# Two transformer blocks on one core: the keys of branch D scaled by VectorE instead of GpSimd, and head roots and norm weights applied in one operation per head

## The chip, the cores and the metric

The kernel runs on one core of a Trainium2 chip. The metric is the device time of one execution in microseconds (us), the median of several runs. Its matrix products run on TensorE (PE), elementwise work and reductions on VectorE (DVE), activations and copies out of PSUM on ScalarE (ACT), small root computations and some table loads on GpSimd (POOL), and the weight loads are issued from SyncE (SP). The engines run side by side and meet at semaphores.

## The reference, cut to what matters

Two blocks follow each other on 256 tokens of width 2048, with 256 context tokens in the first. The change lies in the first block alone, in the norm of the heads of its four attention branches:

```python
def rms_norm(x, g):
    xf = x.astype(jnp.float32)
    y = xf * lax.rsqrt(jnp.mean(xf * xf, axis=-1, keepdims=True) + EPS)
    return (y * g.astype(jnp.float32)).astype(x.dtype)

def first_block(...):
    ...
    h_x = rms_norm(x, norm_g[l]) * (1 + sc_x) + sh_x
    h_c = rms_norm(hc, norm_g[l]) * (1 + sc_c) + sh_c
    px = split_cols(h_x @ w_in[l])
    pc = split_cols(h_c @ w_in[l])
    oa, oa_c = mixer_a(...)      # 4 query heads, 2 key heads of 128; q, k: rms_norm, rope
    ob, ob_c = mixer_b(...)      # 4 and 4 heads of 128; rms_norm, no rope, a bias on the scores
    oc, oc_c = mixer_c(...)      # 4 and 2 heads of 128; rms_norm, rope, window mask and sink
    od, od_c = mixer_d(...)      # 4 and 4 heads of 192 (128 + 64 with rope)
    x = x + gt_x * (jnp.concatenate([oa, ob, oc, od], axis=-1) @ w_out[l])
```

In branch D the keys come from a latent: `ckv @ w_uk` gives 128 columns of each of the four heads, the shared 64 rope columns are put behind them, then `rms_norm(..., k_g)` over the 192 columns, then the rope on the last 64 (latent tokens only). All data is float32; a product is made of three passes over high and low parts.

## The kernel before, in words

Every engine has its program written out by hand; order on an engine is the order of the code, and semaphores join the engines. Nothing is planned at build time.

A weight tile of 128 x 1024 comes into a ring of four (`raw`), ScalarE copies its high part (`whi`, L670), VectorE subtracts to get the low part (`wlo`, L1079), and TensorE multiplies (L1765), some 2.7 us a tile. The stages of the first block are: the modulation; `in1` (15 jobs of 8 tiles, the product with `w_in`); the attention of branch A; a short stage for the latents of D (`kv`); the attention of B, C and D one after the other; and the product with `w_out`. The second block follows.

Head norms have three steps. VectorE (or, for the keys of D, ScalarE at L856, four squares in each of the units 0 to 3 of B) sums squares into columns of the small tile ST. `roots` on GpSimd (L567, L570) makes one over the root in place. Then `scale_heads` on VectorE multiplies the heads of a part with the roots, broadcast along each head (L1154), and with the norm weights, broadcast over the heads (L1157), 768 or 1024 columns at a time. The parts of A, B and C are scaled during `in1`, eight to twelve tiles after their job (`later_in1`), between the `wlo` of two tiles. A part is one block of 128 tokens; the last two parts of a branch are context tokens in the tile `pc`.

In D the two query parts are scaled by VectorE in the attention of B, at its units 5 and 7 (`heads_d1`). The four key parts `kd(0)` to `kd(3)`, 4 heads x 192 columns each, are scaled by GpSimd right after it has made the roots of D (L618 to L624), a multiplication with the roots and one with the weights for each, and it then counts `kd_scaled`. VectorE applies the ropes of D: query part 0 at unit 6 of B, and in C at unit 0 (query part 1), 3 and 4 (key parts 0 and 1, behind a wait for `kd_scaled`).

The attention of a branch has 8 units (4 heads x 2 token blocks). For each unit TensorE makes the scores (L1928, and L1930 in D), VectorE adds a mask (L1274, B and C), takes the maximum (L1275) and its negative (L1278, or L1280 and L1281 with the sink in C), ScalarE takes the exponential (L763), TensorE transposes the probabilities (L1878), ScalarE copies them, TensorE multiplies with the values (L1939), and VectorE divides and gates (`output1`: L1286 in C, L1287, L1304), counted in `o_done`. VectorE's order in `attend1` is: scores of unit u + 2, output of unit u - 1, then the side work of unit u. TensorE's order is: transposes of u, scores of u + 2, values of u - 1. Ahead of a branch TensorE transposes its heads (L1870). The values of unit u wait for the output of unit u - 2.

## Time and profile before

| what | before |
|---|---|
| median of 3 runs | 2368.04 us (2367.92 to 2368.23) |
| the profiled execution's own time | 2368.59 us |
| span of the profile | 2366.8 us |
| PE busy | 2253.2 us (95%) |
| VectorE busy | 1397.2 us (59%) |
| ScalarE busy | 989.5 us (42%) |
| GpSimd busy | 110.8 us (5%) |
| mean granted TensorE clock | 0.981 |

The span runs from the first to the last instruction of the profiled execution, and 1.8 us of its own time lie around it. In the profile's pages a busy PE is one with a matmul in it; a row of a timeline gives start, duration, engine, line, operation, output<-inputs and their count, and in brackets how long the engine sat idle before it and for whom. Durations of successive rows of one engine overlap by some 0.08 us, so the distance of two starts is what an instruction costs its queue. The granted clock is given as a share of full speed: 1.00 is 2.4 GHz, 0.50 is 1.2 GHz.

### The profile page before, as it was taken

Reading aid. Unit: us, or ns where it says so; the run is one execution under the profiler, and the core shown is the slowest. Engines: PE = TensorE matmul, PEld = TensorE weight load, DVE = VectorE, ACT = ScalarE, POOL = GpSimd, SP = SyncE. Lnnn points to the kernel's source line nnn. Section 1 sums busy time; section 2 is a strip of 40 time slices with the busy share of each in tenths; the row PEclk is TensorE's granted clock in tenths of the full one; section 3 lists DMA queues with packets and bytes.
Section 4 is the critical chain, followed back from the end, with each engine's and each line's share of the span. In section 5 each row is a group of like instructions: output and inputs, shape, how many; then the busy total and the mean of one; then the engine's idle time right before and its main releaser. Section 6 shows DMA issues by size and latency. Waiting matters only on the chain.

```text
span 2366.8 us, 33302 instructions
## 1 busy us (share of the span) xinstructions
PE 2253.2 (95%) x13134; PEld 1927.9 (81%) x13134; DVE 1397.2 (59%) x1955; ACT 989.5 (42%) x1413; POOL 110.8 (5%) x106
## 2 busy tenths in 40 slices
PE   5899999998799899999989999999999999999998
PEld 1387888996568788998759888899999999788877
DVE  1357565634745577676566544667767776544465
ACT  1333232334544444444456544444444443344453
POOL 1000000002300021000000000000000000000000
PEclk8999999999899999999989999999999999999999
DMA  9975565543025466556400466556565665666554
GB/s 367 348 217 167 186 213 169 152 128 93 1 71 187 138 187 192 175 183 199 142 1 1 147 202 195 149 174 186 178 194 169 185 184 165 205 194 192 194 165 164
DMA packets 209084, 399.86 MB, mean 169 GB/s; under 512 B 15257, under 2 KB 23965, under 8 KB 208012
## 3 DMA queue, kind: packets, MB, share of 16 engines
q1 hardware_dynamic: 205520, 386.71, 51.9%
q0 software_dynamic: 2160, 7.20, 1.3%
q10 hardware_dynamic: 1292, 4.41, 0.5%
q8 instruction: 77, 1.26, 0.2%
q14 instruction: 35, 0.29, 0.0%
HBM read 395.25 MB, written 3.01 MB: 168 GB/s over the span
## 4 chain that ended last, share of the span: by engine, by line
PE 86%; DVE 6%; DMA 4%; ACT 2%; issue 1%; POOL 1%; SPq 0%; DVEq 0%; ACTq 0%
PE bank L1765 51%; PE bank L1776 27%; DMA ada_ring<-in_w_ada 4%; PE bank L1878 1%; PE bank L2046 1%; PE bank L1939 1%; PE bank L1861 1%; PE bank L1928 1%; PE bank L2059 1%; DVE wlo L1079 1%; PE bank L1870 0%; PE bank L1930 0%; POOL st L570 0%; PE bank L1905 0%; ACT kt L677 0%
## 5 line engine op out<-in xcount | busy, mean ns | idle before, releaser
L1079 DVE TENSOR_TENSOR wlo<-raw,whi 128x1024 fp32r<-128x1024 f32 (+2 forms) x649 | 773.5, 1204 | 584.7 <-ACT whi L670 570.3
L670 ACT ACTIVATE whi<-raw 128x1024 fp32r<-128x1024 f32 (+2 forms) x649 | 669.6, 1045 | 858.8 <-PE bank L1765 413.2
L1765 PE MATMUL bank<-whi,xl 128*128 128x512 f32 (+2 forms) x1904 | 734.0, 386 | 20.1 <-DVE wlo L1079 10.0
L1765 PE MATMUL bank<-whi,xh 128*128 128x512 f32 (+2 forms) x1904 | 728.4, 383 | 0.0
L1765 PE MATMUL bank<-wlo,xh 128*128 128x512 f32 (+2 forms) x1904 | 728.2, 382 | 0.0
L1776 PE MATMUL bank<-xl,whi 128*128 128x256 f32 x1792 | 507.9, 283 | 0.3 <-DVE xl L1128 0.3
L1776 PE MATMUL bank<-xh,wlo 128*128 128x256 f32 x1792 | 507.3, 283 | 0.0
L1776 PE MATMUL bank<-xh,whi 128*128 128x256 f32 x1792 | 507.2, 283 | 0.0
L1765 PEld LDWEIGHTS bank<-whi,xl 128*128 128x128 f32 x1904 | 359.1, 189 | 93.9 <-DVE wlo L1079 12.5
L1765 PEld LDWEIGHTS bank<-wlo,xh 128*128 128x128 f32 x1904 | 359.2, 189 | 68.7
L1765 PEld LDWEIGHTS bank<-whi,xh 128*128 128x128 f32 x1904 | 359.3, 189 | 65.7
L1776 PEld LDWEIGHTS bank<-xl,whi 128*128 128x128 f32 x1792 | 344.3, 192 | 0.7 <-DVE xl L1128 0.7
L1776 PEld LDWEIGHTS bank<-xh,whi 128*128 128x128 f32 x1792 | 344.2, 192 | 0.0
L1776 PEld LDWEIGHTS bank<-xh,wlo 128*128 128x128 f32 x1792 | 344.2, 192 | 0.0
L1905 PE MATMUL bank<-ada_ring,ct_wide 128*32 128x512 f32 x256 | 65.1, 672 | 18.4 <-DMA ada_ring<-in_w_ada 16.8
L763 ACT ACTIVATE probs<-bank,st 128x512 f32<-128x512 f32 (+2 forms) x96 | 48.2, 508 | 69.1 <-DVE st L1281 41.6
L1275 DVE TENSOR_REDUCE st<-bank 128x1 f32<-128x512 f32 (+2 forms) x56 | 38.7, 691 | 60.5 <-PE bank L2046 24.9
L677 ACT ACTIVATE px<-bank 128x512 f32<-128x512 f32 (+2 forms) x36 | 18.3, 563 | 98.7 <-PE bank L1765 98.7
L1905 PEld LDWEIGHTS bank<-ada_ring,ct_wide 128*32 128x32 f32 x256 | 9.5, 115 | 60.3 <-DMA ada_ring<-in_w_ada 49.7
L1878 PE MATMUL bank<-ident,probs 128*128 128x128 f32 x224 | 37.3, 293 | 20.7 <-ACT st L767 15.5
L567 POOL TENSOR_SCALAR st<-st 128x16 f32<-128x16 f32 (+4 forms) x13 | 11.5, 883 | 895.6 <-ACT tmp L995 307.8
L1878 PEld LDWEIGHTS bank<-ident,probs 128*128 128x128 f32 x224 | 27.8, 155 | 29.6 <-ACT st L767 18.2
(310 smaller groups left out, 1570.5 us busy)
## 6 DMA issues: line engine op xcount, KB each, us to landing
raw<-in_w_in SPq DMA_DIRECT2D x216, 512.0 KB, 4.4
raw<-in_w_up SPq DMA_DIRECT2D x176, 512.0 KB, 3.7
raw<-in_w_out SPq DMA_DIRECT2D x96, 512.0 KB, 4.6
raw<-in_w_down SPq DMA_DIRECT2D x88, 512.0 KB, 4.8
ada_ring<-in_w_ada SPq DMA_DIRECT2D x64, 512.0 KB, 11.6
gate_w<-in_w_ada SPq DMA_DIRECT2D x32, 512.0 KB, 3.9
raw<-in_w_ple_gate SPq DMA_DIRECT2D x32, 512.0 KB, 4.9
raw<-in_w_in SPq DMA_DIRECT2D x16, 384.0 KB, 3.3
```

What stands on the lines that cost most here:

```text
L670: nc.scalar.activation(whi[:, slot, 0:size], raw[:, slot, 0:size], ACT.Copy).then_inc(hi_ready, 1)
L763: ins = nc.scalar.activation(buf[:, u % 2, i * width:(i + 1) * width], bank[u % 2][:, i * width:(i + 1) * width], ACT.Exp, bias=NM[:, u % ...
L1079: tt_(wlo[:, slot, 0:size], raw[:, slot, 0:size], whi[:, slot, 0:size].bitcast(F32), ALU.subtract).then_inc(lo_ready, 1)
L1275: own(nc.vector.tensor_reduce(MX[:, u % 4, 0:nh], bank[u % 2][:, :].rearrange("p (h k) -> p h k", h=nh), AX, ALU.max))
L1765: ins = mm(b4[tt][:, 0:width], x[:, o:o + P], w, start=k == 0 and i == 0, stop=k == last and i == 2)
L1776: ins = mm(b4[f][:, 0:256], w[:, slot, o:o + P], x[:, k * 256:(k + 1) * 256], start=k == 0 and i == 0, stop=k == last and i == 2)
L1861: ins = nc.tensor.transpose(round_bank(r)[:, i * P:(i + 1) * P], src, ID[:, :])
L1878: ins = nc.tensor.transpose(bank[2 + u % 2][:, i * P:(i + 1) * P], buf[:, u % 2, i * P:(i + 1) * P], ID[:, :])
L1905: ins = mm(ada_bank(j)[q:q + 32, :], CT32[:, k, :], ADA[:, slot, c * W:(c + 1) * W], start=k < 4, stop=k >= KD - 4)
L1928: ins = mm(bank[u % 2][:, :], QT[:, h, t * P:(t + 1) * P], KT[:, j, :], start=True, stop=m != "D")
L1939: ins = mm(bank[4 + u % 2][:, 0:P], PT[:, u % 2, blk * P:(blk + 1) * P], value1(m, h, blk), start=blk == 0, stop=blk == 3)
L2046: ins = mm(bank[u % 2][:, i * w:(i + 1) * w], QT2[:, h // 2, t * P:(t + 1) * P], KT2[:, h // 4, h % 2, 0:w], start=False, stop=True)
```

## The change: what it does

GpSimd's eight multiplications go, with its counting of `kd_scaled` and VectorE's wait for it. `scale_heads` no longer makes two passes over a part, but one instruction per head, `(x * root) * weights`, with the root as a scalar for each partition, and this in all branches. The key parts of D are scaled by VectorE in the attention of C: parts 2 and 3 at its unit 1, parts 4 and 5 at its unit 2.

```diff
@@ GpSimd @@
             roots(SSQ["D"], 24, 192)
-            g.wait_ge(rstd, 6)
-            for tt in range(4):
-                col = SSQ["D"] + 8 + 4 * tt
-                own(nc.gpsimd.tensor_tensor(kd(tt), kd(tt), ST[:, col:col + 4].rearrange(
-                    "p (h d) -> p h d", d=1).to_broadcast([P, 4, 192]), ALU.mult))
-                nc.gpsimd.tensor_tensor(kd(tt), kd(tt), G1D[:, 192:384].rearrange(
-                    "p (h d) -> p h d", h=1).to_broadcast([P, 4, 192]), ALU.mult).then_inc(kd_scaled, 1)
             g.wait_ge(o_done, 32)
@@ VectorE, scale_heads @@
-                own(tt_(src, src, per_head(col, src.shape[1], src.shape[2]), ALU.mult))
                 h = 0
                 for n, gain in gains:
-                    ins = tt_(src[:, h:h + n, :], src[:, h:h + n, :], over_heads(gain, n), ALU.mult)
+                    for k in range(h, h + n):
+                        ins = stt(src[:, k, :], src[:, k, :], ST[:, col + k:col + k + 1], gain, ALU.mult, ALU.mult)
                     h += n
                 own(ins)
@@ VectorE, heads_d2 (side work of the attention of C) @@
                 if k == 0:
                     head_rope("D", 1)
+                if k in (1, 2):
+                    head_scale("D", 2 * k)
+                    head_scale("D", 2 * k + 1)
                 if k in (3, 4):
-                    dve.wait_ge(kd_scaled, 4)
                     head_rope("D", k - 1)
```

Two places show how VectorE's order moves. The first is in `in1`, where the second query and key part and then the two context parts of A are scaled between tiles (`px` and `pc` are the projections, `st` holds the roots, `gains_qk` the weights, `wlo` is the low part of a tile). Before:

```order
L1079 TENSOR_TENSOR wlo<-raw,whi 128x1024
L1154 TENSOR_TENSOR px<-px,st 128x768
L1157 TENSOR_TENSOR px<-px,gains_qk 128x512
L1157 TENSOR_TENSOR px<-px,gains_qk 128x256
...
L1154 TENSOR_TENSOR pc<-pc,st 128x256
L1157 TENSOR_TENSOR pc<-pc,gains_qk 128x256
L1154 TENSOR_TENSOR pc<-pc,st 128x256
L1157 TENSOR_TENSOR pc<-pc,gains_qk 128x256
L1079 TENSOR_TENSOR wlo<-raw,whi 128x1024
```

And now (the change has eight lines fewer ahead of these):

```order
L1149 SCALAR_TENSOR_TENSOR px<-px,st,gains_qk 128x128 x6
L1071 TENSOR_TENSOR wlo<-raw,whi 128x1024
...
L1071 TENSOR_TENSOR wlo<-raw,whi 128x1024
L1149 SCALAR_TENSOR_TENSOR pc<-pc,st,gains_qk 128x128 x4
L1071 TENSOR_TENSOR wlo<-raw,whi 128x1024
```

Each part is passed over once, in pieces of 128 columns, and what stands between the parts is as it was.

The second place is VectorE in the attention of C, from the output of its unit 0 to the scores of its unit 4 (`o` is the branches' output, `cmask` the window mask). Before:

```order
L1304 SCALAR_TENSOR_TENSOR o_83<-bank,st,px 128x128
L1274 TENSOR_TENSOR bank<-bank,cmask 128x128
L1275 TENSOR_REDUCE st<-bank 128x1
L1280 SCALAR_TENSOR_TENSOR st<-st,sink_93 128x1
L1281 TENSOR_TENSOR st<-st,sink_93 128x1
L1286 TENSOR_TENSOR st<-st 128x1
L1287 RECIPROCAL st<-st 128x1
L1304 SCALAR_TENSOR_TENSOR o_83<-bank,st,px 128x128
L1274 TENSOR_TENSOR bank<-bank,cmask 128x128
```

And now:

```order
L1296 SCALAR_TENSOR_TENSOR o_83<-bank,st,px 128x128
L1149 SCALAR_TENSOR_TENSOR px<-px,st,gains_qk_d 128x192 x8
L1266 TENSOR_TENSOR bank<-bank,cmask 128x128
L1267 TENSOR_REDUCE st<-bank 128x1
L1272 SCALAR_TENSOR_TENSOR st<-st,sink_93 128x1
L1273 TENSOR_TENSOR st<-st,sink_93 128x1
L1278 TENSOR_TENSOR st<-st 128x1
L1279 RECIPROCAL st<-st 128x1
L1296 SCALAR_TENSOR_TENSOR o_83<-bank,st,px 128x128
L1149 SCALAR_TENSOR_TENSOR px<-px,st,gains_qk_d 128x192 x8
L1266 TENSOR_TENSOR bank<-bank,cmask 128x128
```

Sixteen instructions of 128 x 192 are new here, ahead of the scores of the units 3 and 4 of C.

## Rows read from the trace of the kernel before

**Rows 1.** The page, part 1: busy time, share of the span, instructions

```profile
PE 2253.2 (95%) x13134; PEld 1927.9 (81%) x13134; DVE 1397.2 (59%) x1955; ACT 989.5 (42%) x1413; POOL 110.8 (5%) x106
```

**Rows 2.** Timeline of PE, attention of B's end, C and D's start

```profile
620.66 0.68 PE L1939 MATMUL bank<-pc,probs_t 128*128 128x128 f32 x4 [2.06 <-DVE o L1304]
...
624.74 1.98 PE L1928 MATMUL bank<-kt,qt 128*128 128x512 f32 x4 [0.69 <-ACT kt L677]
634.38 1.12 PE L1878 MATMUL bank<-ident,probs 128*128 128x128 f32 x4 [7.66 <-ACT st L767]
...
640.73 0.60 PE L1878 MATMUL bank<-ident,probs 128*128 128x128 f32 x4
...
653.80 1.12 PE L1878 MATMUL bank<-ident,probs 128*128 128x128 f32 x4 [1.91 <-ACT st L767]
```

**Rows 3.** Windows: us, PE, PEld, DVE, ACT, POOL busy (count), PEclk, DMA, GB/s

```profile
300.00:400.00 100.00, 100.00 (x443) 82.78 (x442) 55.98 (x59) 32.52 (x36) 0.00 (x0) 1.00 0.61 203
...
634.00:637.00 3.00, 2.62 (x7) 1.48 (x7) 0.68 (x3) 1.69 (x7) 0.00 (x0) 0.50 0.00 0
...
654.00:658.00 4.00, 4.00 (x23) 4.00 (x23) 2.92 (x9) 0.84 (x2) 0.00 (x0) 0.60 0.01 2
```

**Rows 4.** Timeline of POOL: roots of D, first and last of eight multiplications

```profile
612.61 4.19 POOL L570 TENSOR_TENSOR st<-st 128x24 f32<-128x24 f32 x1
616.88 2.24 POOL L621 TENSOR_TENSOR px<-px,st 128x768 f32<-128x768 f32 x1
...
630.79 2.40 POOL L623 TENSOR_TENSOR px<-px,gains_qk_d 128x768 f32<-128x768 f32 x1
```

**Rows 5.** Timeline of DVE, end of the attention of B

```profile
617.82 2.11 DVE L1157 TENSOR_TENSOR px<-px,gains_qk_d 128x768 f32<-128x768 f32 x1
...
620.16 0.35 DVE L1304 SCALAR_TENSOR_TENSOR o<-bank,st,px 128x128 f32<-128x128 f32 x1
620.43 1.31 DVE L1167 TENSOR_TENSOR rope_tmp<-px,rope_tab_d 128x128 f32<-128x128 f32 x1
...
632.02 0.29 DVE L1274 TENSOR_TENSOR bank<-bank,cmask 128x128 f32<-128x128 f32 x1
```

**Rows 6.** Timeline of DVE, attention of C

```profile
637.24 0.30 DVE L1274 TENSOR_TENSOR bank<-bank,cmask 128x128 f32<-128x128 f32 x1 [2.49 <-PE bank L1928]
...
638.58 0.29 DVE L1167 TENSOR_TENSOR rope_tmp<-px,rope_tab_d 128x128 f32<-128x128 f32 x1
...
640.03 0.30 DVE L1274 TENSOR_TENSOR bank<-bank,cmask 128x128 f32<-128x128 f32 x1
...
642.23 0.30 DVE L1274 TENSOR_TENSOR bank<-bank,cmask 128x128 f32<-128x128 f32 x1
...
644.46 0.29 DVE L1274 TENSOR_TENSOR bank<-bank,cmask 128x128 f32<-128x128 f32 x1
...
646.44 0.28 DVE L1167 TENSOR_TENSOR rope_tmp<-px,rope_tab_d 128x128 f32<-128x128 f32 x1
```

**Rows 7.** Timeline of DVE in in1, the parts of A

```profile
206.36 0.95 DVE L1154 TENSOR_TENSOR px<-px,st 128x768 f32<-128x768 f32 x1
...
208.41 1.22 DVE L1079 TENSOR_TENSOR wlo<-raw,whi 128x1024 fp32r<-128x1024 f32 x1
...
213.75 0.42 DVE L1154 TENSOR_TENSOR pc<-pc,st 128x256 f32<-128x256 f32 x1
...
214.67 0.43 DVE L1154 TENSOR_TENSOR pc<-pc,st 128x256 f32<-128x256 f32 x1
```

**Rows 8.** Timeline of PE in in1, waits for a low part

```profile
213.89 0.50 PE L1765 MATMUL bank<-whi,xl 128*128 128x512 f32 x1 [1.18 <-DVE wlo L1079]
...
220.10 0.50 PE L1765 MATMUL bank<-whi,xl 128*128 128x512 f32 x1
```

**Rows 9.** Groups of VectorE instructions by shape, scalar by partition: count, busy, mean ns

```profile
L1225 DVE SCALAR_TENSOR_TENSOR gate_acc<-gate_w,st,gate_acc 128x512 f32<-128x512 f32 x60 | 44.9, 749 | 1.1
...
L1517 DVE SCALAR_TENSOR_TENSOR conv_tmp<-xbc,cols,conv_tmp 128x255 f32<-128x255 f32 x24 | 10.6, 482 | 0.4
```

More of the change, by code:

```diff
@@ L296, in build @@
         dt_rows, dt_t = sem("dt_rows"), sem("dt_transposed")
-        kd_scaled = sem("kd_scaled")
         s_dq = sem("d_query_squares")
```

## The prediction

> **What bounds the kernel now.** I read the page first. TensorE holds a matmul in 95% of the span, VectorE works in 59%, GpSimd in 5% [rows 1]: an edit of VectorE and GpSimd can pay only where TensorE waits for one of them. So I went through TensorE's timeline for such waits near the lines that change. There are two places.
>
> The first is in1. The parts of A are scaled between two low parts, VectorE works without a pause from about 201 to 220 us, and TensorE waits for a low part, 1.18 us in the longest case [rows 8]. The parts of B are scaled with the same code about 100 us later, but there TensorE is busy for 100.00 of 100 us [rows 3], and for C it looks the same. So only A counts.
>
> The second is the end of the attention of B. TensorE waits 2.06 us for an output of VectorE, makes the scores of C from 624.74 on, and then waits 7.66 us for the first exponential of C [rows 2]. The clock is at 0.50 (1.2 GHz) when it resumes [rows 3]. VectorE is never idle here: from the roots' end (612.61 + 4.19 = 616.80 [rows 4]) to the first mask of C at 632.02 [rows 5] it is 15.2 us of scaling, rope and outputs. And it is slow: a multiplication of 768 columns takes 2.11 us [rows 5] against 0.95 in in1 [rows 7]; the first rope instruction takes 1.31 us [rows 5] against 0.29 in C [rows 6]. Those are the microseconds in which GpSimd's eight multiplications run, 616.88 to 633.2 [rows 4]. The rope as a whole takes 1.45 us without them (638.58 to 640.03 [rows 6]). I read this as VectorE and GpSimd waiting for each other at SBUF. The Trainium skill, "SBUF — State Buffer", section "Who interferes with whom", says that a VectorE instruction with two SBUF inputs contends with a GpSimd instruction that reads SBUF; by that, every slow row here is slow for one reason, and the trace agrees.
>
> **Price of the new instruction.** The trace has instructions of this kind, a product with a scalar for each partition and a second SBUF tensor: 482 ns at 255 columns, 749 ns at 512 [rows 9], so 1.04 ns a column and 0.35 us at 128, which is also what the output takes [rows 5]. The queue needs less: 0.27 from one start to the next (620.16 to 620.43 [rows 5]), that is 0.08 less. So 0.27 us a head of 128 and, by interpolation, 0.34 a head of 192 (0.42 long). A part of D is 3 x 0.34 + 0.42 = 1.45 us with its wait. Nothing shows the 192-column form itself; its bounds are 0.27 (128 columns) and 0.40 (255 columns), and I take 0.34, as both neighbours lie on one line.
>
> The Trainium skill speaks against many small instructions: "VectorE: DVE Perf Modes", section on the TRN2 errata, puts a fixed latency on each SBUF instruction and advises 512 or more columns. By its formula of 58 cycles and one a column, an estimate, a head of 192 costs 0.26 us and the sum below would end 1.3 us lower. The rows decide: they have the fixed cost, but one pass of many small instructions replaces two passes of large ones.
>
> **Part 1: scaling of A in in1.** A part of 768 columns went from 206.36 to 208.41, 2.05 us [rows 7]; now 5 x 0.27 + 0.35 = 1.70, with the wait 1.71: 0.34 saved. A context part went from 213.75 to 214.67, 0.92 us [rows 7]; now 0.27 + 0.35 + 0.03 = 0.65: 0.27 saved. Two of each lie ahead of the low part for which TensorE starts at 220.10 [rows 8]: 2 x 0.34 + 2 x 0.27 = 1.2 us earlier. TensorE can use it, as it waited three or four times on the way, and the largest wait, 1.18 us at 213.89 [rows 8], is itself about that size. **1.2 us** saved, bounds 0 (weight loads become what it waits for) and 1.3. In B and C the shorter scaling lies beside a busy TensorE: nothing.
>
> **Part 2: the end of B.** Without GpSimd, VectorE's list from 616.84 is: part 1.45, output 0.47, rope 1.45, output 0.47, part 1.45, output 0.47, done at 622.6. But TensorE sets the start of C then. It waited for the output begun at 620.16 and started at 620.66 [rows 5, 2]. That output now begins at 616.84 + 1.45 + 0.2 (reciprocal) = 618.48, 1.68 us earlier, and the scores of C begin at 624.74 - 1.68 = 623.06. From the scores' start to VectorE's mask I estimate 1.06 (1.98 us for the four passes of two scores [rows 2], half of it, and a little latency). C begins on VectorE at 624.1 instead of 632.02: **7.9 us** saved.
>
> **Part 3: the clock at C's start.** Before, transposes began at 634.38 and the mask they lead to at 637.24, 2.86 us at 0.50 clock [rows 2, 6, 3]; at full clock the same pieces took 1.50 (640.73 to 642.23 [rows 2, 6]). TensorE's idle time there shrinks from 7.66 to about 1.5 us, so I take full clock: **1.4 us** saved.
>
> **Part 4: the keys of D inside C.** Sixteen instructions, four parts x 1.45 = **5.8 us** of VectorE in the units 1 and 2. VectorE sets the pace of C: 2.20 us from 640.03 to 642.23, 2.23 to 644.46 [rows 6], back to back but for short waits, so I count all of it; bounds 16 x 0.27 = 4.3 and 16 x 0.40 = 6.4. Queued behind it are the mask and maximum of the units 3 and 4, then their exponentials on ScalarE and transposes on TensorE. What it does fill are the waits for TensorE in these two units: 1.98 us is the same work without a wait (644.46 to 646.44 [rows 6]), so 2 x 0.22 = **0.4 us** comes back. The two ropes behind it are unchanged and no longer need a semaphore of GpSimd.
>
> **Part 5: what GpSimd loses.** Nobody but VectorE waited for its multiplications; its next work waits for the end of D's attention. No DMA moves past another. Nothing.
>
> **The sum.** C and all behind it: 7.9 + 1.4 - 5.8 + 0.4 = 3.9 us earlier. With in1: 5.1 us. The later stages only move. The profiled execution took 2368.59 us (span 2366.8 and 1.8 around it) and would take 2363.5; it lies 0.55 above the median of the runs, 2368.04, which gives **2362.9 us**. About 0.2% (4.7 us) is what a measurement of this kernel can tell from no change, so the sum lies just beyond it.
>
> **Rivals.**
> *Forecast, 0.54: 2362.9.* It assumes that C's end is as now: the transposes of its last unit start at 653.80 behind a wait of 1.91 us and take 1.12 us instead of 0.60 [rows 2], as the clock is at 0.60 of full in the mean over 4 us in which TensorE is busy throughout [rows 3].
> *Full clock at C's end, 0.27: 2361.3.* Those 4.00 x (1 - 0.60) = 1.6 us go too. The gaps ahead of that place are as large as now, which speaks against it; but new gaps of some 2.6 us in units 1 and 2 (a VectorE unit of 4.9 us against TensorE's 2.2) may make the clock fall earlier, where it is hidden (a unit of 4.4 us at half clock still fits in 4.9), and it may be back up in time.
> *In1 gives nothing, 0.12: 2364.1.* If loads, not low parts, set the pace behind A. ScalarE has its tile early there, which speaks against it.
> *GpSimd is not why VectorE is slow, 0.03: 2371.1, slower.* Then the B end keeps its slowness (parts 2.9 each, rope 6.5, outputs 1.4: 13.7 instead of 15.2 us, 1.5 saved) and C pays 5.8: 4.3 - 1.2 = 3.1 us slower. It decides if the stretch of 15.2 us shrinks by less than 4.6. Against it: the slow rows end with GpSimd's last multiplication.
> *The new instruction runs at half rate, 0.02: 2369.0, slower.* Then it costs 0.53 a head of 192 and 0.40 a head of 128. A's parts take 0.45 longer each, 0.9 us later in in1; C begins 0.8 later than forecast and its four parts cost 9.0: 7.1 + 1.4 + 0.4 - 9.0 = -0.1. In all 1.0 us slower. The Trainium skill, "Vector Engine (DVE) Microarchitecture Reference", section "Points that are easy to get wrong", says that this kind of instruction with two SBUF sources that aren't bf16 halves its throughput; by that rule this would be the outcome. The 749 ns for 512 fp32 columns [rows 9], one column a cycle of 1.04 ns, speak against it.
> The rest, 0.02, is for what I don't see.
>
> **How the numbers follow.** The price of the sixteen instructions alone moves the forecast from 1.5 us lower to 0.6 higher, in1 by 1.2 higher. The range takes in the full clock with a bit of a lower price, and in1 with nothing and the higher price: 2360.5 to 2365.3. Faster by over 0.2% (below 2363.3) is 0.6 of the forecast's case and nearly all of the full clock's: 0.60. Within 0.2%: 0.38. Slower by over 0.2%: 0.02, as even the two slower rivals end within 0.2%.
>
> **What would show it.** VectorE's multiplications and ropes between the roots of D and C last 0.29 to 0.42 us; TensorE's wait ahead of the first transposes of C is some 1.5 us, at clock 1.00; eight instructions of 192 columns take 2.9 us in each of the units 1 and 2 of C, and D's start comes 3.9 us earlier against the start of B. In1 ends 1.2 us earlier. I am wrong if the instructions are longer than 0.42 us, if the clock is at half where C waits for TensorE, or if the 1.2 us of in1 are lost before B.

## The result, and the profile after

The changed kernel takes **2359.98 us** (median of 8 runs, 2358.52 to 2361.26), the kernel before on the same chip 2367.53 us (8 runs, 2365.41 to 2368.3): ratio 0.997, 95% interval 0.9959 to 0.9981, that is 4.5 to 9.7 us less. The prediction said 2362.9 with a range of 2360.5 to 2365.3, so the time lies 0.5 us below the range: the sign is right, the gain is 7.5 us (7.1 between the means) and not 5.1. Half a microsecond of the distance to 2362.9 is in the starting point: the prediction subtracted from 2368.04, the median of three runs, and eight give 2367.53. The profiled execution took 2360.47 us. Its page:

```profile
span 2358.7 us, 33342 instructions
PE 2246.2 (95%) x13134; PEld 1923.1 (82%) x13134; DVE 1389.7 (59%) x2001; ACT 988.8 (42%) x1413; POOL 94.8 (4%) x98
```

The shares stand as in [rows 1], GpSimd lost 16.0 us of work. VectorE's timeline from the end of B to unit 2 of C, beside [rows 5, 6]:

```profile
613.84 1.41 DVE L1149 SCALAR_TENSOR_TENSOR px<-px,st,gains_qk_d 128x192 f32<-128x192 f32 x4 [0.29 <-POOL st L569]
615.48 0.35 DVE L1296 SCALAR_TENSOR_TENSOR o<-bank,st,px 128x128 f32<-128x128 f32 x1
615.75 0.28 DVE L1159 TENSOR_TENSOR rope_tmp<-px,rope_tab_d 128x128 f32<-128x128 f32 x1
...
617.66 1.39 DVE L1149 SCALAR_TENSOR_TENSOR px<-px,st,gains_qk_d 128x192 f32<-128x192 f32 x4
...
621.23 0.30 DVE L1266 TENSOR_TENSOR bank<-bank,cmask 128x128 f32<-128x128 f32 x1 [1.59 <-PE bank L1922]
...
625.15 0.30 DVE L1266 TENSOR_TENSOR bank<-bank,cmask 128x128 f32<-128x128 f32 x1 [1.19 <-PE bank L1922]
...
629.91 2.84 DVE L1149 SCALAR_TENSOR_TENSOR px<-px,st,gains_qk_d 128x192 f32<-128x192 f32 x8
...
634.76 2.84 DVE L1149 SCALAR_TENSOR_TENSOR px<-px,st,gains_qk_d 128x192 f32<-128x192 f32 x8
```

A part of D (four heads) takes 1.41 us, the first instruction of the rope 0.28. From the roots (613.81) to the first mask of C it is 7.4 us instead of 15.2, and 1.59 of them are now a wait for TensorE. From C's first mask to its third it is 3.92 us instead of 5.22 (632.02 to 637.24 in [rows 5, 6]). The eight instructions in each of the units 1 and 2 of C take 2.84 us. TensorE's timeline in the same place, beside [rows 2]:

```profile
615.98 0.68 PE L1933 MATMUL bank<-pc,probs_t 128*128 128x128 f32 x4 [0.37 <-DVE o L1296]
...
620.06 1.98 PE L1922 MATMUL bank<-kt,qt 128*128 128x512 f32 x4 [0.69 <-ACT kt L669]
623.60 0.66 PE L1872 MATMUL bank<-ident,probs 128*128 128x128 f32 x4 [1.55 <-ACT st L759]
...
635.15 0.72 PE L1872 MATMUL bank<-ident,probs 128*128 128x128 f32 x4 [2.44 <-ACT st L759]
...
646.98 0.66 PE L1872 MATMUL bank<-ident,probs 128*128 128x128 f32 x4 [1.90 <-ACT st L759]
```

The wait of 2.06 us for an output is 0.37, the one of 7.66 us for the first exponential is 1.55, and the four transposes behind it last 0.66 us, so at full clock. The new waits, 2.44 us the largest, stand at the units where the keys are scaled. The last unit's transposes last 0.66 us instead of 1.12 behind a wait of the same size. TensorE's clock by windows (us, PE busy and its count, granted clock, DMA share, GB/s), beside [rows 3]:

```profile
631.00:634.00 3.00, 1.70 (x10) 1.00 0.00 0
634.00:637.00 3.00, 1.85 (x6) 0.77 0.00 0
637.00:640.00 3.00, 2.22 (x9) 0.66 0.00 0
640.00:644.00 4.00, 2.97 (x19) 1.00 0.02 4
...
654.00:658.00 4.00, 2.94 (x21) 1.00 0.00 0
```

The half clock has moved: it falls between 634 and 640 us, beside VectorE's scaling of keys, and is over before C's end. It delays nothing there: VectorE's masks of C's units 3 to 6 start at 627.93, 632.78, 637.63 and 641.07. The first distance, at full clock, is 4.85 us; the second, which ends beside the half clock, is 4.85 too; and the third is 3.44, where before has 3.42 at full clock (644.46 to 647.88). In in1, beside [rows 7, 8]:

```profile
205.73 1.66 DVE L1149 SCALAR_TENSOR_TENSOR px<-px,st,gains_qk 128x128 f32<-128x128 f32 x6
...
212.76 1.26 DVE L1149 SCALAR_TENSOR_TENSOR pc<-pc,st,gains_qk 128x128 f32<-128x128 f32 x4
```

A part of six heads takes 1.66 us (1.70 forecast), two context parts 1.26 (1.30).

**Where the time went.** Distances in us between two fixed rows, in the first profile of before, in two further ones of the same kernel (below), and after:

| stretch | before | before, others | after | after, others | change on like clock |
|---|---|---|---|---|---|
| in1: first scaling of A to A's first gate product | 17.87 | 17.88, 17.87 | 16.62 | 16.62, 16.62 | -1.25 |
| in1: squares of C to squares of the latents | 112.85 | 112.87, 114.47 | 112.31 | 110.74, 112.35 | -0.53 |
| B: squares of D's queries to the first mask | 11.68 | 10.77, 10.76 | 10.77 | 10.77, 10.76 | 0 |
| B: first scaling of D to the first mask of C | 15.19 | 15.20, 15.20 | 7.39 | 7.38, 7.38 | -7.81 |
| C: first mask to third mask | 5.22 | 5.22, 5.22 | 3.92 | 3.93, 3.92 | -1.30 |
| C: third mask to the transposes of D's heads | 20.45 | 18.70, 18.70 | 24.20 | 24.22, 24.23 | +5.51 |

The last column sums to **-5.4 us**; the rest doesn't part the two kernels, but it isn't steady: over all profiles the time ahead of A's squares is 183.7 to 187.0 us, and the time from the projection behind D to the end 1670.9 to 1673.1, where no kernel of this document has other code. The two first profiles lie 8.1 us apart. 5.4 of it is the sum, 1.75 is C's end (20.45 against 18.70) and 0.9 the start of B (11.68 against 10.77). Both are places where, of these six, only the first profile of before shows half clock. So they are no sure gain of the change: the start of B takes 11.69 us with half clock in x14 too, a kernel with the change.

### The profile page after: what moved, and what is told of

Read it like the earlier page. It is cut to its first block, busy times and chain, and to the rows that moved or that the text cites. A ratio compares the mean times of both kernels' runs of the same rounds, so it can differ in the third digit from the quotient of the medians.

```text
span 2358.7 us, 33342 instructions
## 1 busy us (share of the span) xinstructions
PE 2246.2 (95%) x13134; PEld 1923.1 (82%) x13134; DVE 1389.7 (59%) x2001; ACT 988.8 (42%) x1413; POOL 94.8 (4%) x98
## 3 DMA queue, kind: packets, MB, share of 16 engines
q8 instruction: 77, 1.26, 0.2%
## 4 chain that ended last, share of the span: by engine, by line
PE 87%; DVE 5%; DMA 4%; ACT 2%; issue 1%; POOL 1%; SPq 0%; DVEq 0%; ACTq 0%
PE bank L1759 52%; PE bank L1770 27%; DMA ada_ring<-in_w_ada 4%; PE bank L2040 1%; PE bank L1872 1%; PE bank L1855 1%; PE bank L1933 1%; PE bank L2053 1%; PE bank L1922 1%; DVE wlo L1071 1%; PE bank L1864 0%; ACT kt L669 0%; DVE px L1149 0%; PE bank L1899 0%; DVE st L1267 0%
```

## The experiments

**The two parts of the change apart.** x1_fused_only is the kernel before with this edit alone; GpSimd keeps the keys:

```diff
-                own(tt_(src, src, per_head(col, src.shape[1], src.shape[2]), ALU.mult))
-                    ins = tt_(src[:, h:h + n, :], src[:, h:h + n, :], over_heads(gain, n), ALU.mult)
+                    for k in range(h, h + n):
+                        ins = stt(src[:, k, :], src[:, k, :], ST[:, col + k:col + k + 1], gain, ALU.mult, ALU.mult)
```

> The kernel before with one instruction per head in scale_heads, GpSimd still scales the keys of D. My theory (a VectorE instruction with two SBUF inputs waits for the GpSimd instruction that is running, whatever its own length): in1 1.2 us earlier; at the end of B the fourteen short two-input instructions of VectorE (4 + 6 + 4) share GpSimd's 16 us with its eight multiplications, so several last 1.0 to 2.0 us though they need 0.3 to 0.4, and C's first mask comes no earlier after the roots of D than before (15.2 us), perhaps 1 us later. In all 0 to 2 us faster than before. Rival (GpSimd and VectorE share the bandwidth, every instruction is stretched by the same factor of about 2): the parts of D shrink from 3.1 and 4.2 us to some 2.9 each, C starts 1.5 us earlier, in all 2.7 us or more faster. Rival (VectorE is slow there by itself): as the second.

x2_move_only is the changed kernel with these lines put back, so that VectorE scales the keys in C in two passes.

> The changed kernel with the old scaling in two passes; the keys of D are scaled by VectorE in C. My theory: in1 keeps the time of before (no 1.2 us); the query parts of D take 2.0 us each (0.96 + 0.96 and waits) instead of 1.45, so C starts 0.5 us later than in the changed kernel; the keys cost 4 x 2.0 = 8.0 us of VectorE in C instead of 5.7: 2.3 later. In all 4.0 us slower than the changed kernel, 3 to 4 us faster than before; the clock may add or take 1.6. Rival (the fused instruction is what makes the gain): no faster than before.

Measured: x1 2365.58 us, ratio 0.999 (0.998 to 0.9999), in the mean 2.4 us less than before; x2 2366.23 us, 0.9992 (0.9983 to 1.0002), 1.4 us less. Together they give 3.8, the whole change 7.4: each makes the other worth more. x1 was expected to gain 0 to 2 us, x2 3 to 4. x1's timelines show why the parts don't add, VectorE first, then GpSimd:

```profile
612.45 7.03 DVE L1157 SCALAR_TENSOR_TENSOR px<-px,st,gains_qk_d 128x192 f32<-128x192 f32 x4 [0.29 <-POOL st L570]
...
627.03 1.39 DVE L1157 SCALAR_TENSOR_TENSOR px<-px,st,gains_qk_d 128x192 f32<-128x192 f32 x4
```

```profile
612.50 1.47 POOL L621 TENSOR_TENSOR px<-px,st 128x768 f32<-128x768 f32 x1
614.04 1.81 POOL L623 TENSOR_TENSOR px<-px,gains_qk_d 128x768 f32<-128x768 f32 x1
...
624.38 1.81 POOL L623 TENSOR_TENSOR px<-px,gains_qk_d 128x768 f32<-128x768 f32 x1
```

Four short instructions take 7.03 us beside GpSimd and 1.39 once it is done, 0.8 us after its last row. That is 1.76 us for each of them, about the duration of one of GpSimd's, and they start at 612.45, 614.10, 615.99 and 617.52, GpSimd's at 612.50, 614.04, 615.80 and 617.47. Not every short instruction waits: of the rope's six behind them, two last 0.28 us in x1 and three in x5 (below). A long pass over 768 columns took 2.11 [rows 5] instead of 0.95, so two passes lose some 2.3 us and four short instructions lose 5.6. So the fused form is the worse one as long as GpSimd works (the stretch from D's scaling to C is 16.48 us in x1, 15.19 before), and the better one when it doesn't. By the rows x1 gains 1.0 us: 1.8 in in1, less 1.3 here, and 0.5 in C. In x2 that stretch falls to 7.93 us, but the keys cost 7.7 in C (26.40 against 18.70) instead of 5.5. With the 1.30 of C's start that leaves 0.9 us by the rows, beside the 1.4 measured.

**Both kernels again, and in1 alone.** x3_before_again, x11_before_third, x4_after_again and x12_after_third are the two kernels unchanged. x8_in1_only is the kernel before with the fused form for A, B and C and D as it was:

```diff
+                if src.shape[2] == P:
+                    h = 0
+                    for n, gain in gains:
+                        for k in range(h, h + n):
+                            ins = stt(src[:, k, :], src[:, k, :], ST[:, col + k:col + k + 1], gain, ALU.mult, ALU.mult)
+                        h += n
+                    own(ins)
+                    return
```

> The kernel before, unchanged, for a second profile. If the clock at the start of B (0.79 in the first profile), at the start of C (0.50) and at the end of C (0.60) belongs to the kernel's own gaps, the second profile shows the same three; if it is chance, at least one of them is at 1.00 and the stretch from the last job of in1 to D's heads differs by 0.9 to 1.6 us.

> The changed kernel, unchanged, for a second profile and three more rounds. Theory: 7.9 + 1.4 - 5.7 + 0.4 = 4.0 us earlier from B's start to D's heads, plus up to 1.6 where the clock is full at C's end, and 1.2 in in1; what the first profile shows more (0.9 at B's start, 0.5 between the parts of C and the end of in1) is chance of the clock and the loads and changes from run to run. So the same lines within 0.1 us in VectorE's list, the granted clock different in one of the three places, and a time of 2359 to 2363.

> A third profile of the kernel before. The measured difference is 7 us, the stretches of like clock add up to 5.4. If the rest is TensorE's clock at half in more places of the kernel before (C's end 20.4 instead of 18.7, B's start 11.7 instead of 10.8, in1 near 415 us), this one shows at least one of them, and the changed kernel's profiles do not.

> A third profile of the changed kernel, for the same question. If the rest is chance, the stretches ahead of C vary as in the kernel before; C's third mask to D's heads stays 24.2 in all three, as VectorE and not TensorE sets its pace.

> The kernel before with one instruction per head in the branches A, B and C alone; D and GpSimd as before. Theory by now: VectorE holds TensorE up both at A's parts (1.26 us gained in the changed kernel) and at C's (0.53), not at B's: 1.8 us faster than before, all of it ahead of the latents' squares. My prediction had 1.2, from A alone. Rival (shorter scaling only moves the wait to the loads): under 0.5 us. From D's roots on every stretch as before: 15.2, 5.2, 18.7 (20.4 where the clock is low at C's end).

Measured: x3 2366.32 and x11 2368.03 us, x12 2361.38, one execution each; x4 2360.45 us, ratio 0.9967 (0.9954 to 0.9979), in the mean 7.4 less than before; x8 2363.4 us, ratio 0.9984 (0.9975 to 0.9993), in the mean 4.0 us less, give or take 0.9. For x8 that is 2.2 us more than the 1.8 expected. The end of C in x3's timeline and clock:

```profile
653.24 0.66 PE L1878 MATMUL bank<-ident,probs 128*128 128x128 f32 x4 [1.90 <-ACT st L767]
```

```profile
649.00:653.00 4.00, 1.65 (x12) 1.00 0.00 0
653.00:657.00 4.00, 3.51 (x29) 1.00 0.00 2
```

The wait is the same as in [rows 2], the clock is 1.00 where [rows 3] had 0.60. x11, and x7 and x13 (both below), show the same, so the low clock there was one of five.

x8's stretches give the parts of in1: A 1.25 us, and from C's squares 110.74 us where before has 112.9. The half clock has a part in the latter: x8's profile has none between 405 and 425 us. But its eleven executions have a mean granted clock of 0.983, as before has, so less half clock in all doesn't explain the 4.0 us. TensorE in before, from 430 to 450 us, and then in the changed kernel:

```profile
436.52 0.44 PE L1765 MATMUL bank<-whi,xl 128*128 128x384 f32 x1 [0.63 <-DVE wlo L1079]
439.34 0.44 PE L1765 MATMUL bank<-whi,xl 128*128 128x384 f32 x1 [0.45 <-DVE wlo L1079]
442.20 0.44 PE L1765 MATMUL bank<-whi,xl 128*128 128x384 f32 x1 [0.50 <-DVE wlo L1079]
```

```profile
434.97 0.44 PE L1759 MATMUL bank<-whi,xl 128*128 128x384 f32 x1 [0.64 <-DVE wlo L1071]
440.11 0.44 PE L1759 MATMUL bank<-whi,xl 128*128 128x384 f32 x1 [0.48 <-DVE wlo L1071]
```

Here C's parts are scaled, and one wait of three is gone: 0.5 us. Some 20 us ahead of it the clock falls behind a block of 32 matmuls of two columns (the gate's columns). Windows of before, of x4 and of x11:

```profile
408.00:410.00 2.00, 2.00 (x21) 1.00 0.90 251
410.00:412.00 2.00, 2.00 (x16) 0.86 0.42 51
412.00:414.00 2.00, 2.00 (x6) 0.50 0.59 223
414.00:416.00 2.00, 2.00 (x8) 0.79 0.70 197
```

```profile
412.00:414.00 2.00, 2.00 (x10) 1.00 0.55 212
```

```profile
412.00:414.00 2.00, 2.00 (x7) 0.50 0.65 236
414.00:416.00 2.00, 2.00 (x6) 0.50 0.67 178
```

In x4 the clock doesn't fall, in before for some 3.4 us, in x11 for twice that, with PE busy throughout. It costs 1.6 us each time (112.31 against 110.74 after, 114.47 against 112.87 before). Over all profiles up to x12, the five with the old scaling in in1 (before, x2, x3, x7, x11) have seven such stretches, the nine with the new one seven. That is 1.4 against 0.8, or 1.0 us in the mean.

**Is it GpSimd?** x5_gpsimd_beside is the changed kernel in which GpSimd does eight multiplications again, on a tile that nobody reads, and VectorE waits for them at D's end:

```diff
             roots(SSQ["D"], 24, 192)
+            for tt in range(4):
+                for gain in (G1D[:, 0:192], G1D[:, 192:384]):
+                    v = G1B[:, :].rearrange("p (h d) -> p h d", h=4)
+                    ins = nc.gpsimd.tensor_tensor(v, v, gain.rearrange(
+                        "p (h d) -> p h d", h=1).to_broadcast([P, 4, 192]), ALU.mult)
+                    own(ins)
+            g.sem_inc(g_beside, 1)
```

> The changed kernel, and after the roots of D GpSimd multiplies eight times 768 columns of a tile that nobody needs any more (same shape, two SBUF inputs). Nothing waits for it before the end of D. My theory (a two-input VectorE instruction waits for the running GpSimd instruction): the first four instructions of 192 columns last 7 us together instead of 1.4 as in the fused kernel with GpSimd's scaling, the stretch from the roots of D to C's first mask grows from 7.4 to 15 or 16.5 us, and the kernel is 7 to 9 us slower than the changed one, that is about as slow as before. Rival (VectorE was slow for another reason): no slower than the changed kernel.

Measured: 2373.21 us, ratio 1.0024 (1.0014 to 1.0034), 5.9 us over before and 13 over the changed kernel. VectorE, then GpSimd:

```profile
614.99 7.60 DVE L1157 SCALAR_TENSOR_TENSOR px<-px,st,gains_qk_d 128x192 f32<-128x192 f32 x4 [0.29 <-POOL st L570]
...
629.17 2.37 DVE L1157 SCALAR_TENSOR_TENSOR px<-px,st,gains_qk_d 128x192 f32<-128x192 f32 x4
```

```profile
614.94 15.40 POOL L621 TENSOR_TENSOR gains_qk<-gains_qk,gains_qk_d 128x768 f32<-128x768 f32 x8
```

GpSimd writes a tile that VectorE doesn't touch, and still the part lasts 7.60 us. It is GpSimd's running, not a dependence on its results. The two read one tile in common, the weights of D, but that isn't it: three of the rope's instructions, which read other tiles, last 1.32, 1.90 and 1.79 us. The stretch to the first mask of C is 17.04 us (15 to 16.5 were expected), C's start is at half clock again (5.22 us to the third mask), and C's keys are paid as well. The two stretches account for 11.0 of the 13 us; 7 to 9 were expected.

**What do the keys cost in C?** x6_keys_unscaled is the changed kernel without these lines, and so leaves the keys of D without norm and weights:

```diff
-                if k in (1, 2):
-                    head_scale("D", 2 * k)
-                    head_scale("D", 2 * k + 1)
```

> The changed kernel without the sixteen instructions in C: the keys of D are left unscaled. My theory (VectorE sets the pace of C, and 0.2 us in each of two units is cover): from C's third mask to D's heads 18.7 us instead of 24.2, 5.5 us faster than the changed kernel. Rival (part of it lies beside waits for TensorE and ScalarE): 2 to 4 us faster.

Measured: 2357.72 us, ratio 0.9954 (0.9938 to 0.9971), in the mean 9.9 us under before, which is 2.5 less than x4's 7.4; with four executions that is good to 2.4 us. So the time lies under the expected 5.5 and within the rival's 2 to 4. In the profile the stretch to D's heads falls from 24.2 to 19.54 us, 4.7 less and not 5.5: without the keys the clock is low again at the end of C, as its windows show:

```profile
640.00:644.00 4.00, 2.10 (x16) 0.94 0.02 6
644.00:648.00 4.00, 3.85 (x22) 0.64 0.00 0
```

**The clock at C's start.** x7_pe_kept_busy is the kernel before in which TensorE, while it waits for C's first exponential, makes 56 transposes of the identity into a bank that is free:

```diff
+                if m == "C":
+                    for i in range(56):
+                        nc.tensor.transpose(bank[6][:, (i % 4) * P:(i % 4 + 1) * P], ID[:, :], ID[:, :])
```

> The kernel before with 56 transposes of the identity into a bank that is free, between the scores of C's first two units and the first transposes of C (TensorE would wait there for 7.7 us; they take some 6.2 at full clock). Theory (the half clock at C's start comes from that wait and costs 1.3 us): the clock stays at 1.00, first to third mask of C takes 3.9 us instead of 5.2, and the kernel is 1.3 us faster, or 3 us where the clock at C's end stays up too. Rival (the clock falls for another reason, or the cost is elsewhere): 5.2 us as before, and no gain.

Measured: 2366.34 us, 0.9998 (0.9989 to 1.0008). VectorE's first and third mask of C:

```profile
632.47 0.29 DVE L1274 TENSOR_TENSOR bank<-bank,cmask 128x128 f32<-128x128 f32 x1
...
636.39 0.30 DVE L1274 TENSOR_TENSOR bank<-bank,cmask 128x128 f32<-128x128 f32 x1 [1.19 <-PE bank L1928]
```

The clock is at 1.00 there, and the distance from C's first to third mask falls from 5.22 to 3.92 us, as in the changed kernel, so those 1.30 us are the clock's. The time doesn't show them: in the mean it is 0.3 us under before, give or take 0.7, where 1.3 was expected. In its profile the stretch from the projection to the end is 1.0 us longer than in x3 or x11. The code there is the same in every kernel, and its length goes from 1670.9 to 1673.1 us over the profiles, so the edit need not be the reason; it isn't settled.

**Cheaper places.** If C pays for VectorE's work and B's middle doesn't, it should go there. x9_squares_early is the changed kernel with the squares of D's keys on VectorE before B and not on ScalarE in B, so that the roots come earlier:

```diff
-                    if m == "B" and u - u0 < 4:
...
-                            own(nc.scalar.activation(RT[:, 0, 0:192], kd(u - u0)[:, h, :], ACT.Square,
...
-            dve.sem_inc(s_dq, 1)
+            dve.wait_ge(evac, J_KV + 1)
+            for i in range(2, 6):
+                head_squares("D", i)
+            dve.sem_inc(sums, 1)
```

x10_side_work_moved is x9 with these places too:

```diff
-                if k in (5, 7):
-                    head_scale("D", (k - 5) // 2)
-                if k == 6:
-                    head_rope("D", 0)
+                if k in (2, 4):
+                    head_scale("D", (k - 2) // 2)
+                if k in (3, 5):
+                    head_rope("D", (k - 3) // 2)
+                if k >= 6:
+                    head_scale("D", k - 4)
+                if k == 7:
+                    head_scale("D", 4)
```

with the last key part at C's unit 0 and the key ropes at its units 1 and 2.

> The version with VectorE's early squares of the keys, but scalings and ropes left at their units (B 5 to 7, C 0 to 4). It parts the two edits of the faster version, whose stretch from B's first mask to D's heads was 49.9 us against 55.2 with the clock full. Theory: the early squares bring D's scaling to unit 5 of B some 4 us earlier (four units x 0.9) and the rest stays: 51 us; the moved side work is worth the other 1 to 2. Rival (the squares alone bring all of it): 50 us.

> A version that should beat both. VectorE squares the keys of D before the attention of B, where it waits 6.8 us for the first scores (four parts x 1.95 = 7.8 us), instead of ScalarE in the first four units of B; the scalings and ropes of D then begin at unit 2 of B and end at unit 2 of C. Theory (ScalarE sets a pace of 3.1 us in the first units of B, TensorE would do 2.2): B's first mask 1.0 us later, B's units 0 to 3 take 0.9 less each, and the scalings fill the gap at C's start; B's first mask to D's heads 55.2 - 7 = 48 us; in all 5 to 7 us faster than the changed kernel. Rival (VectorE is then so full that the moved squares are only paid elsewhere): within 2 us of the changed kernel.

Measured: x9 2358.75 us, ratio 0.9966 (0.9954 to 0.9978); x10 2355.32 us, ratio 0.995 (0.9933 to 0.9966), 11.4 us under before in the mean. In x9 the scaling of D comes 3.9 us earlier behind B's first mask (15.82 for 19.68), but that mask comes 1.2 later behind the squares of D's queries (11.99 for 10.77), as the squares of the keys now lie between them. Of the 2.6 us left, the stretch from the projection to the end takes 1.7 back in the profile (1673.03 us for 1671.38). The code there is the same, but TensorE is at half clock for some 10 us from 780 us on and 7 from 1166 on, against 7 and 3 at these places in the changed kernel's profile. Over the executions, the means of the two kernels against before differ by 1.0 us. In x10 VectorE scales beside the units of B:

```profile
604.49 1.40 DVE L1141 SCALAR_TENSOR_TENSOR px<-px,st,gains_qk_d 128x192 f32<-128x192 f32 x4
```

and C's third mask to D's heads is 18.45 us instead of 24.2. The stretch from D's scaling to C's mask is 16.87, but it begins 9 us earlier in B (10.66 instead of 19.68 behind B's mask): from B's mask to C's it is 27.5 us, 0.5 more than in the changed kernel but 4.3 more than in x9 (23.20). From B's first mask to D's heads the changed kernel takes 55.2 us, x9 51.4 and x10 49.9: 3.9 come from the early squares, which cost 1.2 ahead of B's mask in both, and 1.4 from the moved scalings and ropes. Against the changed kernel x10 gains 4.0 us by the means, where 5 to 7 were expected (and 48 us for 49.9).

**Is the rest the clock in in1?** Open was why 7.4 us are measured where the stretches give 5.4. x13_before_spread is the kernel before, x14_after_spread the changed one, x15_moved_and_spread x10, each with the block of 32 small matmuls taken apart:

```diff
-                            for k in range(KD):
+                        if 8 * 9 + 2 <= n < 8 * 9 + 6:
+                            for k in range(4 * (n - 8 * 9 - 2), 4 * (n - 8 * 9 - 2) + 4):
...
-                            ins.then_inc(s_gc, 1)
+                            if k == KD - 1:
+                                ins.then_inc(s_gc, 1)
```

> The kernel before, with the 32 two-column matmuls of in1 (the gate's columns, the sums over gate_acc) no longer in one block but in four blocks of eight, behind four successive tiles. Open is why the change measures 7.5 us when the stretches that differ in the profiles make 5.4. Theory A (the clock behind the block): in the profiles of the old scaling TensorE's clock is at 0.50 for one or two stretches of some 3.3 us right behind this block, in those of the new scaling for none or one; at 1.6 to 1.7 us a stretch that is a mean of some 1.5 us between them. With the block spread, the stretches at 0.50 between 405 and 425 us are gone, the stretch from the squares of C to the squares of the latents takes 110.7 us at most (before 112.9 to 114.5), and the time is 2 to 4 us under the kernel before. Rival B (another place): the dips stay or move, the stretch stays above 112 us, and the time is within 1 us of the kernel before.

> The changed kernel with the same spreading. Theory A: the stretch from the squares of C to those of the latents takes 110.2 us or less, no stretch at 0.50 behind 405 us, 0 to 2 us under the changed kernel, and the distance to the kernel before with the spreading shrinks from 7.5 to 5.4 us (4.5 to 6.3). Rival B: the distance between the two stays 7 us or more, so the remainder has nothing to do with this block.

> The version with the keys and ropes of D moved into units where VectorE waits (x10), with the same spreading. Both edits lie at different places, so their gains should add: some 11.4 us plus 1 to 2 us under the kernel before by theory A, 11.4 us by rival B.

Measured, all beside the same 17 runs of before (2367.26): x13 2366.11 us, 0.9996 (0.9987 to 1.0005); x14 2360.5 us, 0.9973 (0.9961 to 0.9984); x15 **2354.19 us**, 0.9945 (0.993 to 0.9961). The clock is 1.00 in all windows from 400 to 430 us in the three profiles, where 12 of the 14 with the one block have a low stretch; so the block was the cause of the low stretches. The distance between x13 and x14 is 5.35 us in the means, give or take 1.7: near theory A's 5.4, but its bounds reach the 7 of rival B, so the two aren't parted. The size of the gain in x13 was missed: 0.9 us in the mean and not 2 to 4, and the stretch from C's squares is 112.72 us, not 110.7. Its rows, TensorE's and VectorE's:

```profile
408.02 0.95 PE L1831 MATMUL bank<-st,gate_acc 128*128 128x2 f32 x8
...
436.47 0.45 PE L1765 MATMUL bank<-whi,xl 128*128 128x384 f32 x1 [1.57 <-DVE wlo L1079]
```

```profile
420.02 0.18 DVE L1232 TENSOR_TENSOR cols<-bank,cols 128x16 f32<-128x16 f32 x1 [3.67 <-PE bank L1831]
```

The last of the four blocks ends 8 us later than the one block did, VectorE now waits 3.67 us for it, and most of what TensorE wins at 412 us it gives back by 436, where a wait for a low part grew from 0.63 to 1.57 us. So the edit has a wait of its own and gives no clean price of a low stretch; that is x11 against x3 and the changed kernel against x4. x14 has the same wait of VectorE and is no faster than the changed kernel (111.46 us, against 110.74 in x4, where 110.2 at most was expected). Both kernels carry it, but not equally: TensorE's wait at this place is 1.57 us in x13 and 1.18 in x14, and from C's squares the two differ by 1.26 us and not by 0.53. So their distance isn't a clean measure of the change without the low stretches either. x15 is the fastest kernel measured, in the mean 13.1 us under before; that the spreading has a part in it isn't shown, as its interval and x10's overlap.

## Why the prediction was right or wrong

- **Where it failed: the term for in1, 1.2 us with bounds 0 and 1.3.** x8, which has the change in in1 alone, gains 4.0 us, give or take 0.9. That is 2.8 more than the term, enough for the whole error of the gain (2.0 us by the means, 2.4 by the medians). One part of the error is plain: "For C it looks the same. So only A counts" was wrong. It was carried over from B's 100 us. TensorE waits three times in the scaling of C, and the change gives 0.5 us there. The scaling of B is hidden, as said: the distance from its squares to C's is 128.88 us in both kernels. With A's 1.25 us the rows show 1.8; the other 2.2 of x8 stay open (see "The rest").
- **The new instruction: right.** The starts of two heads of 192 lie 0.33 us apart (0.34 forecast), those of 128 0.26 (0.27 forecast). By the Trainium skill, "Vector Engine (DVE) Microarchitecture Reference", section "Points that are easy to get wrong", this kind of instruction with two SBUF sources that aren't bf16 would run at half rate. The measurement decides against it: 64 more fp32 columns cost 0.07 us, about 1 ns each, and the rival had 0.53 us for a head of 192.
- **Part 1, 1.2 us for A:** 1.25 measured between A's fixed rows, and the same in x8.
- **Part 2, 7.9 us:** 7.81. x5 shows the reason itself: work of GpSimd that VectorE needs nothing from brings the slowness back. By the Trainium skill, "SBUF — State Buffer", section "Who interferes with whom", a VectorE instruction with two SBUF inputs contends with a GpSimd instruction that reads SBUF; the traces agree, with 7.60 us in x5 and 1.41 without GpSimd. x1 adds how: each of the four short instructions waits about one of GpSimd's.
- **Part 3, 1.4 us:** 1.30, and x7 gets the same 1.30 between the same rows by the clock alone, though its time doesn't show it.
- **Part 4, 5.8 less 0.4:** 5.5 by the rows; x6, which takes the instructions out, gives 4.7 in its profile and 2.5 in time, good to 2.4. The masks behind the instructions are those of C's units 4 and 5 (632.78 and 637.63), not 3 and 4; the sum is the same for both. The parts 2 to 4 together were to give 3.9 us and give 3.6 by the rows; the times of the whole change less x8's leave 3.1 to 3.4.
- **A second step that failed, but a small one: the forecast's assumption "that C's end is as now".** The stretch at half clock in [rows 3] was taken for a property of the kernel; two more profiles of the same code (x3, x11) and two of edited ones (x7, x13) don't have it, and none of after has. The rival "Full clock at C's end" (2361.3) is what happened, and part of the argument for it too: the half clock went to unit 2, where VectorE covers it. But as the low clock is rare before too, it isn't worth 1.6 us to the change, only about 0.4 (1.75 us, in one of five). That its 2361.3 comes nearer to the measured time than the forecast is luck: the gain lies elsewhere.
- **The rest.** 5.4 for the stretches, 0.4 for C's end and 1.0 for the stretches at half clock in in1 make 6.8, beside 7.1 and 7.4 of the means, which are good to 1 us. The first is shown by rows. The last rests on counting in 14 profiles, and with counts of seven in five and seven in nine it may be chance; x13 and x14 come to 5.35, but their bounds reach 7. What the runs do show is where the rest goes: the kernels with the new scaling in in1 gain more than their rows (x8 4.0 for 1.8, x1 2.4 for 1.0, the whole 7.1 to 7.4 for 5.4), those without don't, beyond chance (x2 1.4 for 0.9, x7 0.3 for 1.3). That points to the new order of in1; the cause stays open.
- **The range** began at 2360.5, because the rival with full clock was joined to 0.8 us of a lower price of the instruction and to nothing else. Joined to all of its 1.5 us it would have begun at 2359.8 and held 2359.98, and that would have been luck, as the price was right. Nothing was allowed for C's parts in in1, or for a clock that differs from one execution to the next.
- The other rivals are out: in1 gives its 1.2 us, GpSimd is why VectorE is slow, the new instruction isn't at half rate.

## What to carry to other kernels

Work on GpSimd isn't free for VectorE: count what VectorE's two-input instructions beside it lose, and don't make them many and short there (1.41 us became 7.03); take GpSimd's work away first and shorten then. Before a wait or a low clock of one profile goes into a sum, look at the same place in a second profile, and look at each place where the changed code runs, not at one for all. Side work is cheapest where its engine has slack, but count the way to it too: to spread D's side work over B the squares had to come earlier, and of the 5.8 us that C gets shorter in x10 against x9, B takes 4.3.

## What the runs showed of the hardware

- A VectorE instruction with two SBUF inputs seems to wait for the whole GpSimd instruction that is running: four of 0.41 us took 7.03 us beside GpSimd's of 1.5 to 1.9 us, starting within 0.2 us of one of them each. Some slip through: two of six rope instructions in x1, three of six in x5, last 0.28 us. The last of GpSimd's ended at 626.19, and from 627.03 on the same four took 1.39.
- TensorE's clock falls to 1.2 GHz without an idle gap. In a block of 32 matmuls of two columns (3.63 us, PE busy 100%) it is at 1.00, and behind it at 0.50 for 3.4 us or for twice that, or not at all, in executions of the same code. With the same matmuls in four blocks of 0.95 us it stayed at 1.00 from 400 to 430 us in three profiles.
- A stretch at half clock has a fixed cost only where TensorE sets the pace: 1.6 us behind that block when it came twice instead of once, nothing at 634 to 640 us of the changed kernel, where VectorE is the later one (4.85 us a unit with and without it).
